# Twelve of the 48 input-projection blocks computed inside attention, with the convolution blocks last and the probabilities turned by plain transposes

### Which function is being tuned?

```python
h = rmsnorm(x, norm_mix_g)
q, k, v, f_logit, z, xbc, dt_raw, g_attn, g_ssd = jnp.split(h @ w_in, IN_SPLITS, axis=-1)
# attention, 8 heads of 64, causal, with a forget gate: F = cumsum(log_sigmoid(f_logit + b_f))
s = einsum("bhqd,bhkd->bhqk", q, k) * scale + F[..., None] - F[:, :, None, :]
y_attn = einsum("bhqk,bhkd->bhqd", softmax(where(causal, s, -inf)), v)
# state space
xbc = silu(causal_depthwise_conv(xbc, conv_w, conv_b))
y_ssd = rmsnorm(ssd_chunked(...) * silu(z), ssd_norm_g)
merged = sigmoid(g_attn) * (y_attn @ w_br_attn) + sigmoid(g_ssd) * (y_ssd @ w_br_ssd)
x = x + merged @ w_out
x = x + hierarchical_moe(rmsnorm(x, norm_ffn_g), ...)
out = rmsnorm(x, final_g)
```

### Which lines change?

Twelve blocks leave the serial projection: six of queries, keys and values (pairs 2 and 3) and six of the gates. Attention computes them in steps of three matmuls (`fill`), 4 to 8 steps a group, each ahead of a turn, into PSUM bank 7; ScalarE copies them out. Both output groups of attention now share bank 6. The probabilities are scaled in place and turned by transposes, where a scaled diagonal did both. The twelve convolution blocks come behind attention, in `project_last`, where the split of attention's output is made too. Gates are stored as they are, and `merge` takes their sigmoid. At the start the gain is applied by VectorE alone, and its load is issued by ScalarE. The loops over blocks and pairs are unrolled.

```diff
+class BlockWeights:
...
+    def load(self, sp, b):
+        if b >= RING:
+            sp.wait_ge(self.lo_done, b - RING + 1)
+        col = self.cols[b]
+        sp.dma_start(self.raw[:, b % RING, :, :], self.w_cols[:, :, col:col + P]).then_inc(self.loaded[b % RING], DMA)
+    def high(self, act, b):
+        act.wait_ge(self.loaded[b % RING], DMA * (b // RING + 1))
+        act.activation(self.hi[:, b % RING, :, :], self.raw[:, b % RING, :, :], ACT.Copy).then_inc(self.hi_done, 1)
+    def low(self, pool, b):
+        pool.wait_ge(self.hi_done, b + 1)
+        pool.tensor_tensor(self.lo[:, b % RING, :, :], self.raw[:, b % RING, :, :], self.hi[:, b % RING, :, :].bitcast(F32),
+                           ALU.subtract).then_inc(self.lo_done, 1)
+    def product(self, pe, b, out, h_hi, h_lo, half, ks):
+        cols = slice(half * HALF, (half + 1) * HALF)
+        for k in ks:
+            last = three_passes(pe, [out], self.hi[:, b % RING, k, :], self.lo[:, b % RING, k, :], [h_hi[:, k, cols]],
+                                [h_lo[:, k, cols]], k == 0, k == KT - 1)
+        return last
...
+            for b in range(RING, total + ahead + 1):
+                weights.load(sp, b)
+                if b == kept + RING:
+                    decays.store(sp)
...
+FILL = ((4,), (2, 2), (2, 4, 2), (2, 2, 2, 2))
+def fill_at(units, i, m):
+    slots = [(n, k) for n in range(HEADS // 2) for k in range(len(units))]
+    def share(k):
+        g, u = units[k]
+        return FILL[g % len(FILL)][u]
+    before = sum(share(k) for n, k in slots if (n, k) < (i, m))
+    return before, before + share(m)
+def fill_steps(units, i, m):
+    begin, end = fill_at(units, i, m)
+    return [divmod(step, KT) for step in range(begin, end)]
...
+        def arrived(eng, i):
+            if i >= RING:
+                eng.wait_ge(emptied, 6 * (i - 1))
...
+                if n + 3 < len(late) + RING:
+                    weights.load(sp, first + n + 3)
+                if late[n][0] == "gate":
+                    for h in range(2):
+                        sp.wait_ge(emptied, 2 * n + h + 1)
+                        sp.dma_start(gate_rows[late[n][1]][:, h * HALF:(h + 1) * HALF], stage[:, h, :]).then_inc(stored[h], DMA)
...
-            def make_diag(i, n):
+            def normalise(i, n):
                 dve.wait_ge(expd, RING + TILES * i + n + 1)
                 dve.reciprocal(inv_sum[:, n:n + 1], row_sum[:, n:n + 1]).then_inc(inverted, 1)
                 dve.wait_ge(inverted, TILES * i + n + 1)
-                dve.tensor_scalar(diag[:, n % PROBS, :], c.ident[:, :], inv_sum[:, n:n + 1], None, ALU.mult).then_inc(diag_done, 1)
+                row = probs[:, n % PROBS, 0:(n % TT + 1) * P]
+                dve.tensor_scalar(row, row, inv_sum[:, n:n + 1], None, ALU.mult).then_inc(normalised, 1)
...
+            def empty(j):
+                n, h = j // 2, j % 2
+                kind, to = late[n]
+                act.wait_ge(filled, j + 1)
+                if kind == "k":
+                    act.wait_ge(k_lo_done, 2 * to - 2)
+                    dest = kv[:, to % RING, 0, h * HALF:(h + 1) * HALF]
+                elif kind == "v":
+                    act.wait_ge(v_turned, to - 1)
+                    dest = kv[:, to % RING, 1, h * HALF:(h + 1) * HALF]
+                elif kind == "q":
+                    dest = y[:, to, h * HALF:(h + 1) * HALF]
+                else:
+                    dest = stage[:, h, :]
+                    before = sum(kind == "gate" for kind, _ in late[:n])
+                    if before:
+                        act.wait_ge(stored[h], DMA * before)
+                act.activation(dest, ps[:, 7, :], ACT.Copy).then_inc(emptied, 1)
+                if h == 0:
+                    weights.high(act, first + n + 1)
+            def empty_at(i, m):
+                for j in range(HALVES):
+                    if ends[j] == (i, m):
+                        empty(j)
...
                     more = g + 1 < GS or not last
                     if more:
                         exponent(*after(i, g)[0])
+                    empty_at(i, ms[0])
                     high(i, ms[0])
                     if g > 0:
                         low_rows(i, g - 1)
                     for k, m in enumerate(ms[1:]):
+                        empty_at(i, m)
                         high(i, m)
                         if k == 0 and more:
                             exponent(*after(i, g)[1])
...
                 low_rows(i, GS - 1)
                 if not last:
                     v_high(i + 1)
-                act.wait_ge(added, RING + GS * i + GS)
...
                 g, u = units[m]
                 if u == 0:
-                    pe.wait_ge(diag_done, TILES * i + 2 * g + 2)
+                    pe.wait_ge(normalised, TILES * i + 2 * g + 2)
                 pe.wait_ge(pt_lo_done, UNITS * i + m + 1)
                 blocks = [(j, n) for j in (2 * u, 2 * u + 1) for n in (2 * g, 2 * g + 1) if j <= n % TT]
                 for k, (j, n) in enumerate(blocks):
-                    last = pe.matmul(ps[:, 4 + m % RING, k * P:(k + 1) * P], probs[:, n % PROBS, j * P:(j + 1) * P],
-                                     diag[:, n % PROBS, :], start=True, stop=True)
+                    last = pe.transpose(ps[:, 4 + m % RING, k * P:(k + 1) * P], probs[:, n % PROBS, j * P:(j + 1) * P],
+                                        c.ident[:, :])
                 last.then_inc(turned, 1)
...
                 pe.wait_ge(pt_lo_done, RING + UNITS * i + m + 1)
                 if u == 0:
-                    pe.wait_ge(added, GS * i + g + 1)
+                    pe.wait_ge(added, RING + GS * i + g)
                 closing = u == g % PER_HEAD
                 for k, j in enumerate((2 * u, 2 * u + 1)):
                     past = closing and k == 1
-                    out = ps[:, 6 + g % RING, P:QW] if past else ps[:, 6 + g % RING, 0:QW]
+                    at = g % RING * QW
+                    out = ps[:, 6, at + P:at + QW] if past else ps[:, 6, at:at + QW]
                     for part in (pt_hi, pt_lo):
                         last = pe.matmul(out, v_split[:, s, j, :], part[:, m % RING, k * QW:k * QW + (P if past else QW)],
                                          start=j == 0 and part is pt_hi, stop=past or (closing and part is pt_lo),
                                          skip_group_check=past)
                 last.then_inc(weighed, 1)
...
+            def fill(i, m):
+                for j, k in fill_steps(units, i, m):
+                    b = first + j // 2
+                    if k == 0:
+                        pe.wait_ge(weights.lo_done, b + 1)
+                        if j > 0:
+                            pe.wait_ge(emptied, j)
+                    last = weights.product(pe, b, ps[:, 7, :], h_hi, h_lo, j % 2, [k])
+                    if k == KT - 1:
+                        last.then_inc(filled, 1)
             def turn_v(i):
-                pe.wait_ge(v_copied, i + 1)
+                arrived(pe, i)
...
                 last.then_inc(v_turned, 1)
...
                     if g == 0:
                         pe.wait_ge(v_ready, i + 1)
                     for k, m in enumerate(range(upto[g], upto[g + 1])):
+                        fill(i, m)
                         turn(i, m)
                         if k == 0 and more:
...
+            def opening(s, i):
+                act.wait_ge(g_loaded[s], 2 * DMA * i + 2 * DMA)
+                act.activation(gate[:, s, :, :], gate[:, s, :, :], ACT.Sigmoid).then_inc(opened, 1)
...
             def scale_gate(n, s, i):
-                pool.wait_ge(g_loaded[s], 2 * DMA * i + 2 * DMA)
+                pool.wait_ge(opened, n + 1)
...
+        kv = nc.alloc_sbuf_tensor_at("kv", [P, RING, 2, SEQ], F32, offset=held_at + size)
+        ya_lo = nc.alloc_sbuf_tensor_at("ya_lo", [P, D_ATTN // P, SEQ], F32R, offset=held_at)
+        ya_hi = nc.alloc_sbuf_tensor_at("ya_hi", [P, D_ATTN // P, SEQ], F32R, offset=held_at + size)
         x2 = nc.alloc_sbuf_tensor_at("x2", [P, TT, D], F32, offset=held_at)
         with ExitStack() as mixer:
             xbc_at = region(nc, mixer, "xbc_at", CB * SEQ * 4)
...
             gated = xbc[:, 0:XB, :]
             merged = xbc[:, 0:KT, :]
             with ExitStack() as early:
...
-                    h_lo = proj.enter_context(nc.sbuf_tensor("h_lo", [P, KT, SEQ], F32R))
...
+                heads = D_ATTN // P
+                col = {"q": COL_Q, "k": COL_Q + D_ATTN, "v": COL_Q + 2 * D_ATTN}
+                now = [("q", 0), ("k", 0), ("v", 0), ("q", 1), ("k", 1), ("v", 1)]
+                late = [(kind, i) for i in range(RING, heads) for kind in "qvk"]
+                late += [("gate", g) for g in range(2 * KT - (3 * heads - len(late)), 2 * KT)]
+                gates_now = 2 * KT - sum(kind == "gate" for kind, _ in late)
+                col_gate = COL_GA
...
+                blocks = [("keep", places[kind](i)) for kind, i in now]
```

(245 more changed lines are left out.)

246 lines of the change are left out of this document (77 added, 169 removed).

### What did one profiled run look like?

The page is one execution under the profiler, slowest core; times in us unless marked ns, Lnnn a source line. Parts: engine busy times, 40 slices in busy tenths (PEclk is TensorE's granted clock), DMA queues, the critical chain, the costliest instruction groups (busy, mean ns, idle before and its releaser), DMA issues. The chain is left out here.

```text
span 2002.5 us, 21922 instructions
## 1 busy us (share of the span) xinstructions
PE 1707.4 (85%) x8054; PEld 1381.2 (69%) x8054; DVE 1093.0 (55%) x1048; ACT 843.6 (42%) x899; POOL 420.4 (21%) x239
## 2 busy tenths in 40 slices
PE   6999999999966777777769979929999999999950
PEld 5888888888855666644447857827888888888840
DVE  5210000005556666568864333267999888889846
ACT  4101212112234555422230022226887777778733
POOL 4121212212223133054524300010111111011100
PEclk9999999999988989977879989959999999999985
DMA  4122232321100000010032333148999999999936
GB/s 139 43 48 59 94 94 94 94 94 52 42 0 1 0 0 0 1 32 21 25 97 82 109 101 116 53 173 317 385 387 382 384 371 372 377 375 376 372 132 236
DMA packets 196787, 306.97 MB, mean 153 GB/s; under 512 B 28384, under 2 KB 98016, under 8 KB 196720
## 3 DMA queue, kind: packets, MB, share of 16 engines
q1 hardware_dynamic: 182752, 271.99, 39.0%
q0 software_dynamic: 9216, 16.80, 2.2%
q10 hardware_dynamic: 4752, 17.30, 2.2%
HBM read 285.03 MB, written 37.78 MB: 161 GB/s over the span
## 5 line engine op out<-in xcount | busy, mean ns | idle before, releaser
L2160 DVE TENSOR_TENSOR weights_lo<-weights_raw,weights_hi 128x2048 fp32r<-128x2048 f32 x192 | 436.6, 2291 | 69.3 <-ACT weights_hi L2101 66.4
L2101 ACT ACTIVATE weights_hi<-weights_raw 128x2048 fp32r<-128x2048 f32 x192 | 366.1, 1919 | 131.1 <-DMA weights_raw<-in_w 73.1
L263 PE MATMUL ps<-h_hi,w_lo 128*128 128x512 f32 x768 | 306.6, 399 | 0.0
L263 PE MATMUL ps<-h_lo,w_hi 128*128 128x512 f32 x768 | 302.9, 394 | 0.0
L263 PE MATMUL ps<-h_hi,w_hi 128*128 128x512 f32 x768 | 302.1, 393 | 0.0
L471 POOL TENSOR_TENSOR w_lo<-w_raw,w_hi 128x1024 fp32r<-128x1024 f32 x48 | 118.7, 2473 | 409.3 <-ACT w_hi L533 409.3
L624 DVE TENSOR_SCALAR mixed<-padded,taps,conv_bias 128x1024 f32<-128x1024 f32 x12 | 9.8, 813 | 326.7 <-ACT padded L540 326.7
L263 PEld LDWEIGHTS ps<-h_lo,w_hi 128*128 128x128 f32 x768 | 144.5, 188 | 37.3
L263 PEld LDWEIGHTS ps<-h_hi,w_hi 128*128 128x128 f32 x768 | 144.4, 188 | 34.4
L263 PEld LDWEIGHTS ps<-h_hi,w_lo 128*128 128x128 f32 x768 | 144.4, 188 | 33.2
L2229 PE MATMUL ps<-weights_hi,x_hi 128*128 128x512 f32 x512 | 161.5, 397 | 0.0
(11 more groups left out here) (307 smaller groups left out, 2928.6 us busy)
## 6 DMA issues: line engine op xcount, KB each, us to landing
weights_raw<-in_w SPq DMA_DIRECT2D x384, 512.0 KB, 6.9
w_raw<-in_w_in SPq DMA_DIRECT2D x48, 512.0 KB, 3.9
gate_rows<-padded ACTq DMA_DIRECT2D x16, 512.0 KB, 2.6
gate<-gate_rows SPq DMA_DIRECT2D x16, 512.0 KB, 4.4
y_tile<-y_rows SPq DMA_DIRECT2D x8, 1024.0 KB, 7.5
x_all<-in_x SPq DMA_DIRECT2D x8, 512.0 KB, 7.0
silu_z<-padded ACTq DMA_DIRECT2D x8, 512.0 KB, 2.6
z_chunk<-silu_z SPq DMA_DIRECT2D x8, 512.0 KB, 4.1
```

Of the source, the lines that this page charges most:

```text
L263: ins = pe.matmul(out[n], a, b[n], start=opens, stop=closes)
L2101: act.activation(weights.hi[:, s, :, :], weights.raw[:, r, :, :], ACT.Copy).then_inc(w_hi_done[s], 1)
L2160: dve.tensor_tensor(weights.lo[:, s, :, :], weights.raw[:, r, :, :], weights.hi[:, s, :, :].bitcast(F32), ALU.subtract).then_inc(w_lo_done ...
```

### What were the times without the change?

| what | value |
|---|---|
| time, median of 3 runs | 2002.35 us (2001.15 to 2006.15) |
| the profiled execution's own time | 2004.3 us |
| its span in the profile | 2002.5 us |
| granted TensorE clock, mean of the span | 0.929 |
| TensorE (PE) busy | 1707.4 us, 85% |
| VectorE (DVE) busy | 1093.0 us, 55% |
| ScalarE (ACT) busy | 843.6 us, 42% |
| GpSimd (POOL) busy | 420.4 us, 21% |

### Faster or slower?

Run time went down by 3.6%.

The kernel after took 1931.97 us (median of 4 runs, 1927.27 to 1935.44) against 2003.77 us before (4 runs), a ratio of 0.964 (95% interval 0.9625 to 0.9656): 72 us faster.

The account below looks back on a forecast made before the run. Projections were taken as bound by TensorE, attention by the engine-to-engine chain. Filled waits 45 plus clock 12, less 3 for VectorE and 3 for a hand-over, gave a 51 us gain: 1951 us, between 1926 and 1978.

Parts of the forecast that it names:

- About 45 of the 62 us of idle time are filled: In attention, steps of three matmuls ahead of each turn fill about 45 of TensorE's 62 us of idle time.
- The start of each head pair stays idle, 10.4 us: At each head pair's start in attention, TensorE still waits for v_split, 10.4 us in all, ahead of the first filling steps.
- A busier TensorE wins back about 12 us by its clock: In attention, a busier TensorE wins back about 12 of roughly 20 us that the 0.89 clock costs on 180.6 busy us.
- Turning by transposes costs 3 us of VectorE: In attention's turn, scaling probabilities instead of the diagonal adds at most 16 us of VectorE work, of which 3 us count.
- One more hand-over costs 3 us, sigmoid and start 1 us or less: Between stages, one more hand-over costs about 3 us; sigmoid in the merge and the longer start are worth 1 us or less.
- The way to the other side: In attention, shared-bank waits could cost 2 us a group over 32 groups, 64 against 51 us: 2015 us; slower given 0.06.

### Why was the prediction right in its direction and range, and wrong in some of its terms?

The forecast was 1951 us, a gain of 51 us, and the time came out at 1931.97 us, a gain of 72 us. The main cause is the one it named: twelve projection blocks, 134 us of TensorE's work, run in the gaps of attention. With the weaving alone, and the old turn by matmuls with a scaled diagonal, the kernel took 1948.9 us against 2002.8 us of before on the same chip, 54 of the 72 us. That being in the same stage is not enough was shown by putting all 48 steps of a head pair in one lump ahead of its first turn: 2017.3 us, against 2005.6 us of before on the chip of that run. The lump kernel has costs of its own, though: TensorE was idle for 57 us more than in the kernel after, and of these 15.6 us are waits for copies at the boundaries of the lump's halves and 28.1 us longer waits for the bank that both output groups share.

The clock has two levels here, 2.4 GHz and 1.2 GHz. The time that TensorE was busy at the lower one tells what it cost: at that level a matmul of the projection followed the one before by 0.42 us, against 0.23 us at the upper, so 45 to 50% of the busy time there is the clock's price. That share is an estimate from these two figures. Summed over the stage, from the first score to the last weighing of one execution each:

| kernel | stage | TensorE busy | idle | busy at 1.2 GHz |
|---|---|---|---|---|
| before | 240.0 us | 180.6 us | 59.4 us | 41.5 us |
| transposes alone | 241.5 us | 167.3 us | 74.2 us | 87.6 us |
| each transpose twice, no weaving | 244.5 us | 178.9 us | 65.6 us | 45.5 us |
| weaving alone, old turn | 324.0 us | 295.3 us | 28.7 us | 16.9 us |
| after | 307.2 us | 269.6 us | 37.6 us | 27.2 us |
| after, steps in one lump | 391.5 us | 296.9 us | 94.6 us | 62.8 us |

1. *About 45 of the 62 us of idle time are filled.* Mis-sized. With the weaving alone TensorE's idle time in attention fell from 59.4 to 28.7 us, 30.7 us. In the kernel after it is 37.6 us.
2. *The start of each head pair stays idle, 10.4 us.* Right: TensorE still waits for the split of the values, 10.1 us, in front of the first filling steps.
3. *A busier TensorE wins back about 12 us by its clock.* Right in mechanism and size. With the weaving alone TensorE was busy at the lower level for 16.9 us instead of 41.5, which is worth 11 to 12 us, and the mean granted clock was 0.97 against 0.90. The same instructions took 19.6 us less busy time in all (295.3 us against 180.6 in attention and 134.3 for the blocks), so 7 to 8 us of it are no clock and stood in no term. A part may be overlap: TensorE stopped for 23 waits where it had stopped for 47, and matmuls that follow each other directly overlap in the trace (0.40 us each, one every 0.23 us). No run separates this.
4. *Turning by transposes costs 3 us of VectorE.* This is the step that failed. It priced VectorE's side and left out TensorE's: the turning line had 576 instructions for 288 blocks, since a float32 matmul is two instructions, and the transposes are 288. Four blocks took 0.60 us where they had taken 1.16. Put on top of the weaving, the transposes brought 17 us (1948.9 to 1932.0) where a loss of 3 us was forecast. Issuing each transpose twice took 22 us of that back (1953.9 against 1932.0), which is the price of the count on TensorE, and the same kernel against the one with the diagonal showed 5 us lost to the scaling of whole rows on VectorE. The bound given for that scaling, at most 16 us of VectorE's time, took the diagonal's mean of 0.49 us for its own cost; undisturbed it took 0.29 us, and the scalings came to 48.9 us against 31.6.
5. *One more hand-over costs 3 us, sigmoid and start 1 us or less.* The hand-overs came out even: the gap ahead of attention was 18.5 us against 21.9, that ahead of the state-space stage 23.7 against 21.7, and the convolution blocks took 1.5 us more than their matmuls. The convolution's tail moved from the first gap to the second, which fits VectorE's busy time there (10.6 to 5.3 us, and 4.3 to 8.5), but was not tried alone. The start gained 3.5 us; it has the gain off GpSimd and the gain's load off the first queue, and neither was tried alone.
6. *The way to the other side*, waits for the one bank that both output groups now share, is real: 9.0 us in the kernel after, and 37.1 us where no filling stands between the groups. It was far from the 64 us that would have turned the outcome.

So 31 us of filled waits, about 12 us of clock, 7 us of busy time without a shown cause, 17 us of transposes and 3.5 us at the start make 71 us. It was partly luck that the sum lay no further off: the 14 us too much in the first term hid most of the 20 us too little in the fourth.

The two halves of the change are not additive. Transposes alone, with projection and attention apart, took 2000.7 us against 2002.8 (ratio 0.9987, 0.9974 to 1.0001), nothing that can be told from zero. By the table, TensorE was busy at the lower level for 46 us more, which costs 21 to 23 us. Without that its busy time would have shrunk by 34 to 36 us, as the count promises, and not by 13. Its idle time rose by 15 us; with each transpose issued twice it was still 6 us over the kernel before, so about 6 of the 15 us go with VectorE's scaling and 9 with the shorter turn. In that kernel the mean clock of the stage was 0.89 against 0.77, and the stage took 244.5 us against 241.5, but the traced execution was the shortest of seven, and the medians are 12 us apart. In a stage bound by waits, TensorE's saved work is given back by clock and by idle time. Only where the weaving had filled the gaps did the shorter turn count, and even there TensorE was busy at the lower level for 10 us more.

### What carries over to other kernels?

Work moved into the waits of a latency-bound stage pays twice, by the filled waits and by the clock of the busy engine, if it stands between the steps that wait: the idle time fell by 31 us, and the clock gave about 12 us more. The same work in one lump ahead of them lost all of it and more, in part through waits for a shared bank that the lump laid open. When an operation changes its form, count its instructions in the profile's rows on each engine that it touches; 576 instructions for 288 blocks stood in the row. And expect a saving on TensorE to be worth little until its gaps are filled: here the same transposes were worth 2 us without the weaving and 17 us with it.

### What did the runs show of the hardware that was not expected?

- The granted clock followed the amount of TensorE's work at a nearly unchanged length of the stage. With 576 turning instructions in attention it was 0.90 (matmuls) and 0.89 (transposes, each twice), with 288 transposes 0.77, over 240 to 245 us each time. These are one traced execution each.
- Adding transposes alone brought the clock up, from 0.77 to 0.89, against 0.90 with float32 matmuls of the same count. The Trainium skill, TensorE: Matmul & The Clock Gate, section Part 4: PE-mode transpose, gives about 275 ns for a transpose in a kernel (after a figure for 128x128 in bf16), and says that the full clock does not engage for this mode, which does not count as busy for the clock in the same way. The duration is near (a mean of 282 ns in the kernel after, in float32). On the clock these two traced executions differ from the page: the transposes did hold it up. That they do so as well as matmuls is not shown: the other six executions with each transpose twice had 0.918 to 0.925 over the whole span, the kernel before on that chip 0.923 to 0.930.
- VectorE's scaling of 512 columns took 0.48 or 0.49 us in five of its eight instances in the kernel with transposes alone, and 2.60 to 2.63 us in the other three, each of which ran while GpSimd was in a subtraction of 2.34 us. The two timelines below show one of either kind (kernel after, then transposes alone). The slow one stands ahead of TensorE's longest wait of that kernel, 4.5 us. The diagonal of the kernel before shows the same: 0.29 us by itself, up to 2.31 us beside GpSimd.

```profile
338.27 0.49 DVE L861 TENSOR_SCALAR probs<-probs,inv_sum 128x512 f32<-128x512 f32 x1
```

```profile
674.02 2.63 DVE L802 TENSOR_SCALAR probs<-probs,inv_sum 128x512 f32<-128x512 f32 x1
674.03 2.34 POOL L779 TENSOR_TENSOR ya_lo<-qkv,ya_hi  x1 [0.33 <-POOL q_ones L770]
...
676.78 1.11 PE L980 MATMUL ps<-ident,probs 128*128 128x128 f32 x4 [4.50 <-DVE probs L802]
```
